# A decoder layer with a routed mixture of experts: another way to route, and half of W2 multiplied in whole fp32

**Trace summary.** One profiled execution on the slowest core, in us unless ns is written; L12 is line 12 of the kernel. 1 busy time (PEld: TensorE's weight loads), 2 busy tenths in 40 slices (PEclk: granted clock), 3 DMA queues, 4 the chain that ended last, 5 costly groups with the idle time before them and its releaser, 6 DMA issues.

```text
span 2606.0 us, 41235 instructions
## 1 busy us (share of the span) xinstructions
PE 2311.8 (89%) x10796; PEld 1794.8 (69%) x10796; DVE 1658.7 (64%) x2228; ACT 1409.4 (54%) x2076; POOL 824.6 (32%) x661
## 2 busy tenths in 40 slices
PE   4999999999999989989779488899999998988992
PEld 3777888987777768844644376777777777776771
DVE  6567212025455441542381488899999989988995
ACT  5168211136666551003301377788888878877883
POOL 1000000000000001000107365666676666666662
PEclk7999999999999999999679799999999999999996
DMA  6111123101011016650303389969799799899985
GB/s 245 55 47 43 50 73 112 34 25 41 33 41 57 33 54 263 224 190 10 114 8 115 100 274 359 348 157 289 211 280 332 210 295 310 269 298 327 286 263 176
DMA packets 292142, 433.31 MB, mean 166 GB/s; under 512 B 12931, under 2 KB 232348, under 8 KB 291773
## 3 DMA queue, kind: packets, MB, share of 16 engines
q1 hardware_dynamic: 247628, 268.90, 29.7%
q0 software_dynamic: 44224, 163.27, 22.6%
q10 hardware_dynamic: 208, 0.07, 0.0%
HBM read 353.35 MB, written 79.37 MB: 166 GB/s over the span
## 4 chain that ended last, share of the span: by engine, by line
PE 56%; DVE 11%; issue 10%; DMA 9%; ACTq 5%; ACT 4%; POOL 3%; DVEq 2%; SPq 0%; POOLq 0%
PE PS L767 14%; PE PS L769 13%; PE PS L768 13%; DMA W<-in_w_e_dram 7%; PE PS L974 4%; DVE W13l L1732 4%; PE PS L878 3%; PE PS L928 2%; POOL slot_table_dram L712 2%; ACTq L517 2%; ACTq L513 2%; ACT W13h L1396 2%; PE PS L906 1%; PE PS L829 1%; PE PS L1014 1%
## 5 line engine op out<-in xcount | busy, mean ns | idle before, releaser
L1732 DVE TENSOR_TENSOR W13l<-W,W13h 128x1024 fp32r<-128x1024 f32 x408 | 560.3, 1411 | 64.7 <-ACT W13h L1396 64.4
L1396 ACT ACTIVATE W13h<-W 128x1024 fp32r x408 | 418.5, 1051 | 48.2 <-DMA W<-in_w_e_dram 37.1
L767 PE MATMUL PS<-W13h,xTh 128*128 128x512 f32 x808 | 326.4, 404 | 85.2 <-DVE xTl L1732 84.9
L734 POOL TENSOR_TENSOR W2l<-W,W2h 128x1024 fp32r<-128x1024 f32 x101 | 281.3, 2785 | 135.9 <-ACT W2h L1405 133.3
L767 PE MATMUL PS<-hH,Wh 128*128 128x512 f32 x768 | 317.2, 413 | 6.4 <-DVE hL L1533 6.1
L769 PE MATMUL PS<-W13h,xTl 128*128 128x512 f32 x808 | 318.3, 394 | 0.0
L768 PE MATMUL PS<-W13l,xTh 128*128 128x512 f32 x808 | 317.7, 393 | 0.0
L769 PE MATMUL PS<-hH,Wl 128*128 128x512 f32 x768 | 301.2, 392 | 0.0
L768 PE MATMUL PS<-hL,Wh 128*128 128x512 f32 x768 | 300.6, 391 | 0.0
L767 PEld LDWEIGHTS PS<-W13h,xTh 128*128 128x128 f32 x808 | 153.4, 190 | 134.6 <-issue 105.6
L1732 DVE TENSOR_TENSOR W2l<-W,W2h 128x1024 fp32r<-128x1024 f32 x101 | 237.7, 2354 | 0.5 <-issue 0.2
(11 more groups left out here) (302 smaller groups left out, 4523.7 us busy)
## 6 DMA issues: line engine op xcount, KB each, us to landing
W<-in_w_e_dram SPq DMA_DIRECT2D x192, 1024.0 KB, 10.3
Wraw<-in_w_in_dram SPq DMA_DIRECT2D x56, 512.0 KB, 3.7
AW<-in_w_ada_dram POOLq DMA_DIRECT2D x12, 2048.0 KB, 13.5
XS<-in_x_dram SPq DMA_DIRECT2D x4, 1024.0 KB, 8.2
Wraw<-in_w_proj_rnn_dram SPq DMA_DIRECT2D x8, 512.0 KB, 3.7
gated_dram<-gateT POOLq DMA_DIRECT2D x8, 512.0 KB, 3.6
heads_hi_dram<-oTh POOLq DMA_DIRECT2D x8, 512.0 KB, 2.9
heads_lo_dram<-oTl POOLq DMA_DIRECT2D x8, 512.0 KB, 3.5
```

The costliest lines, as they stand in the source:

```text
L734: pool.tensor_tensor(W2l[1][:, :], W2[:, ds(par, 1), 1, :].rearrange("p o n -> p (o n)"), W2h[:, 1, :].bitcast(fp32), ALU.subtract).then_i ...
L767: pe.matmul(dst, lh, rh, start=first, stop=False)
L1396: act.activation(W13h[:, b, 2 * c:2 * c + 2, :], W13[:, ds(par, 1), 2 * c:2 * c + 2, :].rearrange("p o k n -> p (o k) n"), ACT.Copy)\
L1732: dve.tensor_tensor(out_, whole, exact.bitcast(fp32), ALU.subtract).then_inc(s, 1)
```

**Starting point.**

- time before, median of 3 runs (lowest to highest): 2618.25 us (2611.18 to 2619.2)
- profiled execution: its time, its span: 2607.63 us, 2606.0 us
- busy share of PE / DVE / ACT / POOL: 89% / 64% / 54% / 32%
- bytes moved by DMA: 433 MB, of them 269 MB by hardware queue 1

**Computes.**

```python
scores = sigmoid(xf @ w_router)                       # 1024 x 64
choice = scores + e_bias
grp_score = top_k(choice.reshape(T, 8, 8), 2)[0].sum(-1)
gmask = one_hot(top_k(grp_score, 4)[1], 8).sum(1) > 0 # 4 of 8 groups
choice = where(repeat(gmask, 8, axis=1), choice, -inf)
top_e = top_k(choice, 8)[1]                           # 8 experts a token
wts = scores[top_e] / (sum + 1e-20) * 2.5
# tokens sorted by expert, each expert padded to blocks of 128 slots
for block, expert e, its 128 tokens tok, their weights wt:
    hb = silu(x[tok] @ w1_e[e]) * (x[tok] @ w3_e[e])  # 1024 -> 256
    acc[tok] += (hb @ w2_e[e]) * wt                   # 256 -> 1024
out = acc + (silu(xf @ w1_s) * (xf @ w3_s)) @ w2_s    # shared expert
```

**Modification.**

- Groups and experts are picked by maxima and match_replace (which marks the found maxima in place) in place of indices and one-hot rows; the two largest of a group of 8 come from a tree of max and min over all tokens at once. The choice is one 0/1 matrix M; weights are scores times M, normalized, and stored beside each token's row in DRAM (64 more columns), so that a gather brings them along.
- The prefix counts are 8 fp32r matmuls of up to 512 columns and 8 small ones, in place of 44 fp32 ones.
- The table of slots in DRAM, its 64 scatters and its return are gone. VectorE builds for each of the 64 pairs (tile of tokens, choice) two 128x128 one-hot matrices, and TensorE multiplies them and sums them in one PSUM bank: the table of tokens. This runs between the tiles of the shared expert. The table of blocks is turned by TensorE instead of a way over DRAM.
- In the blocks only the first half of W2's rows is split. The other half of the sum is one fp32 matmul per output half, on the loaded W2. GpSimd splits nothing any more.
- W1 and W3 are loaded with eight consecutive rows to a partition (8 KB in one piece) and not one row of 1 KB in each of eight places; the transposes of the gathered rows read every eighth column instead.
- Silu and a multiplication by the weight in one VectorE instruction replace Sigmoid, two multiplications, and the scale of the output.

```diff
             def expert_up(e, b):
-                sp.dma_start(W13[:, b, :, 0:FE], a["w1_e"][0, ds(e, 1)].rearrange("o (k p) f -> p (o k) f", p=P))\
+                sp.dma_start(W13[:, b, 0, :, :], a["w1_e"][0, ds(e, 1)].rearrange("o (p k) f -> p (o k) f", p=P))\
                     .then_inc(s_up_loaded[b], 16)
-                sp.dma_start(W13[:, b, :, FE:2 * FE], a["w3_e"][0, ds(e, 1)].rearrange("o (k p) f -> p (o k) f", p=P))\
+                sp.dma_start(W13[:, b, 1, :, :], a["w3_e"][0, ds(e, 1)].rearrange("o (p k) f -> p (o k) f", p=P))\
                     .then_inc(s_up_loaded[b], 16)
...
+                sp.wait_ge(s_h2_stored[b], 16 * (TT // 2))
+            sp.wait_ge(s_h2_turned, TT)
             for b in range(2):
                 expert_up(b, b)
+            sp.wait_ge(s_weights_ready, 1)
+            sp.dma_start(h2d[0:T, D:D + NE].rearrange("(t p) e -> p t e", p=P), wd[:, :, :]).then_inc(s_weights_stored, 16)
...
-            sp.wait_ge(s_sct, 16 * TT * TOP)
-            sp.dma_start(tab[:, :, :], tabd.rearrange("(g s) c -> g s c", s=P)).then_inc(s_table_loaded, 16)
             sp.wait_ge(s_blocks_ready, 2)
-            sp.dma_start(tbd, tbi[:, :]).then_inc(s_blocks_stored, 16)
-            sp.wait_ge(s_blocks_stored, 16)
-            sp.dma_start(tbrow[:, :], tbd.rearrange("(o g) c -> o (g c)", o=1)).then_inc(s_blocks_loaded, 16)
+            sp.wait_ge(s_blocks_loaded, 1)
...
             def next_down(e, b):
                 last = blocks_to(e)
                 hold(sp, s_w2l, last)
-                hold(sp, s_w2lp, last)
+                hold(sp, ro["dn"], last + 1)
                 expert_down(e + 2, b)
...
-            pool.wait_ge(s_tb0, 16)
-            pool.wait_ge(s_slot, 1)
-            for t in range(TT):
-                for k in range(TOP):
-                    pool.indirect_dma_start(tabd, bass.IndirectOffsetOnAxis(slots[:, t * TOP + k:t * TOP + k + 1], 0),
-                                            pv[:, t, k, :], None).then_inc(s_sct, 16)
-
...
-            def down_rest(g):
-
-                par = expert_raw(pool, g)
-                hold(pool, s_w2h, 2 * g + 2)
-                pool.tensor_tensor(W2l[1][:, :], W2[:, ds(par, 1), 1, :].rearrange("p o n -> p (o n)"),
-                                   W2h[:, 1, :].bitcast(fp32), ALU.subtract).then_inc(s_w2lp, 1)
-
...
             for b in range(2):
                 pool.wait_ge(s_shared_stored[b], 16 * TT // 2)
             pool.wait_ge(s_rows_turned, 1)
+            pool.wait_ge(s_wcol, 1)
             gather(2, 0)
             pool.wait_ge(s_rows_turned, 2)
+            pool.wait_ge(s_wcol, 2)
             gather(3, 1)
-            down_rest(0)
             lq.start, lq.n = 4, 0
             with pool.Fori(0, np_) as i:
                 lq.at(i)
                 for j in range(2):
                     g = 2 * i + j + 1
                     hold(pool, s_rows_turned, g + 2)
+                    hold(pool, s_wcol, g + 2)
                     gather(g + 3, j)
-                    down_rest(g)
                     add(g - 1, j, (2 * i + j) * 16 + 32)
...
-            pe.wait_ge(s_M, TT)
-            for t in range(TT):
-                for j in range(t + 1):
-                    pe.matmul(PS[:, 0, t * NE:(t + 1) * NE], (tri if j == t else ones)[:, :], M[:, j, :],
-                              start=(j == 0), stop=(j == t))
+            pe.wait_ge(s_M, 1)
+            one = ones_r[:, :]
+            m8 = M[:, :, :].rearrange("p t e -> p (t e)")
+            pe.matmul(PS[:, 0, :], tri_r[:, :], m8, start=True, stop=False)
+            for j in range(TT - 1):
+                n = TT - 1 - j
+                pe.matmul(PS[:, 0, (j + 1) * NE:], one, M[:, j, :].rearrange("p (o e) -> p o e", o=1)
+                          .broadcast_to([P, n, NE]), start=False, stop=(j == TT - 2))
             for j in range(TT):
-                last = pe.matmul(PS[:, 1, 0:NE], ones[:, :], M[:, j, :], start=(j == 0), stop=(j == TT - 1))
+                last = pe.matmul(PS[:, 1, 0:NE], one, M[:, j, :], start=(j == 0), stop=(j == TT - 1))
             last.then_inc(s_rk, 1)
+
+            def table(t):
+                pe.wait_ge(s_hot, t + 1)
+                if t == 0:
+                    pe.wait_ge(s_sco, 1)
+                for k in range(TOP):
+                    last = pe.matmul(PS[:, 7, 0:P], ohs[:, t % 2, k, :], ohg[:, t % 2, k, :],
+                                     start=(t == 0 and k == 0), stop=(t == TT - 1 and k == TOP - 1))
+                last.then_inc(s_hot_used, 1)
+
...
@@ -1057,19 +1058,25 @@
                     pe.wait_ge(sh["ya"], t)
                     pe.wait_ge(sh["yd"], t)
                 down(sh, t, t % 2, lambda f, half: W2s[:, f, half * HALF:(half + 1) * HALF])
-            pe.wait_ge(s_table_loaded, 16)
-            pe.wait_ge(s_blocks_ready, 1)
-            for c in range(2):
-                pe.transpose(PS[:, c, 0:P], tab[:, :, c], ident[:, :]).then_inc(s_table_turned, 1)
-            pe.wait_ge(s_table_copied, 2)
-            pe.wait_ge(s_blocks_loaded, 16)
+                if 1 <= t <= 4:
+                    table(2 * t - 2)
+                    table(2 * t - 1)
+                if t == 4:
+                    pe.wait_ge(s_blocks_ready, 1)
+                    for c in range(4):
+                        last = pe.matmul(PS[0:1, 1, c * P:(c + 1) * P], tbf[:, c:c + 1], ident[:, :], start=True,
+                                         stop=True)
+                    last.then_inc(s_rows_turned_tb, 1)
+            pe.wait_ge(s_table_copied, 1)
+            pe.wait_ge(s_blocks_ready, 2)
+            pe.wait_ge(s_blocks_loaded, 1)
             np_ = pe.value_load(pendi[0:1, NE:NE + 1], min_val=1, max_val=NBLK // 2 - 1)

             def turn_rows(g, b, xg_round):
...
                 hold(pe, s_rows_gathered[b], xg_round)
                 for k in range(KT):
-                    last = pe.transpose(PS[:, k // 4, (k % 4) * P:(k % 4 + 1) * P], xg[:, b, k * P:(k + 1) * P],
+                    last = pe.transpose(PS[:, k // 4, (k % 4) * P:(k % 4 + 1) * P], xg[:, b, 0:D].rearrange("t (p k) -> t k p", k=KT)[:, k, :],
                                         ident[:, :])
                 last.then_inc(s_rows_turned, 1)
...
-                    last = split(PS[:, 2 + b, :], xTh[:, k, :], xTl[:, k, :], W13h[:, b, k, :], W13l[:, b, k, :],
+                    last = split(PS[:, 2 + b, :], xTh[:, k, :], xTl[:, k, :], W13h[:, b, :, k, :], W13l[:, b, :, k, :],
...
             def block_down(g):
+                par = expert_raw(pe, g)
                 hold(pe, s_hl, g + 1)
                 hold(pe, s_w2l, g + 1)
-                hold(pe, s_w2lp, g + 1)
                 hold(pe, ro["ya"], g + 1)
                 for half in range(2):
-                    n0 = half * HALF
-                    for f in range(FT):
-                        last = split(PS[:, 4 + half, :], hTh[:, f, :], hTl[:, f, :], W2h[:, f, n0:n0 + HALF],
-                                     W2l[f][:, n0:n0 + HALF], f == 0, f == FT - 1)
+                    n = slice(half * HALF, (half + 1) * HALF)
+                    split(PS[:, 4 + half, :], hTh[:, :], hTl[:, :], W2h[:, n], W2l[:, n], True, False)
+                    last = pe.matmul(PS[:, 4 + half, :], hTf[:, :],
+                                     W2[:, ds(par, 1), 1, n].rearrange("p o n -> p (o n)"), start=False, stop=True)
                 last.then_inc(ro["dn"], 1)
...
+                if t == 4:
+                    act.wait_ge(s_hot_used, TT)
+                    act.activation(tokT[:, 0:P], PS[:, 7, 0:P], ACT.Identity, bias=toff[:, 0:1])\
+                        .then_inc(s_table_copied, 1)
+                    act.wait_ge(s_rows_turned_tb, 1)
+                    act.activation(tbrow[0:1, :].rearrange("o (g c) -> o c g", c=4),
+                                   PS[0:1, 1, :].rearrange("o (c g) -> o c g", c=4), ACT.Copy).then_inc(s_blocks_loaded, 1)
...
-                for f in range(FT):
-                    act.activation(W2h[:, f, :], W2[:, ds(par, 1), f, :].rearrange("p o n -> p (o n)"), ACT.Copy)\
-                        .then_inc(s_w2h, 1)
+                act.activation(W2h[:, :], W2[:, ds(par, 1), 0, :].rearrange("p o n -> p (o n)"), ACT.Copy)\
+                    .then_inc(s_w2h, 1)
...
-                act.activation(sgr[:, :], PS[:, 2 + b, 0:FE], ACT.Sigmoid).then_inc(ro["sg"], 1)
+                act.activation(sgr[:, :], PS[:, 2 + b, 0:FE], ACT.Silu).then_inc(ro["sg"], 1)
...
             def hidden_exact(g):
                 hold(act, ro["hT"], g + 1)
-                act.activation(hTh[:, :, :].rearrange("p f n -> p (f n)"), PS[:, 6, 0:FE], ACT.Copy).then_inc(s_hh, 1)
+                act.activation(hTf[:, :], PS[:, 6, P:2 * P], ACT.Copy).then_inc(s_hh, 1)
+                act.activation(hTh[:, :], PS[:, 6, 0:P], ACT.Copy).then_inc(s_hh, 1)

             def outputs(g, b, done):
                 hold(act, ro["dn"], g + 2)
                 hold(act, ro["st"], done)
```

(201 more changed lines are left out.)

81 lines of the change are left out of this document (30 added, 51 removed).

**Effect.** The edit saved 3.7% of the run time.

The changed kernel takes 2518.8 us (median of 4 runs, 2516.1 to 2526.1) against 2617.5; the ratio is 0.9632 (95% interval 0.9604 to 0.9659), 3.7% faster and inside the range. The profiled execution spans 2514.5 us, 91.5 less than before.

What follows compares the result with a forecast made beforehand. The prediction took TensorE as the bound, in routing by the shared expert and in the loop once VectorE drops below it: 2618 - 38 (routing) - 65 (loop), start and tail unchanged, about 2513 us, 8 times in 10 within 2465 to 2570.

Steps and rivals of the forecast that it cites:

- the first block at 1425 instead of 1463 us: Routing: without scatters TensorE's shared expert is the bound; first block starts near 1425 us, about 38 us off.
- Counts and table: Routing: prefix counts and table of tokens add about 10 us to TensorE's shared-expert path.
- TensorE's wait for VectorE: Routing: 15 us of waits in the shared expert for VectorE's slots and one-hots.
- the 1418 that was written: Routing: the shared expert's last tile ends near 1418 us.
- an undisturbed block at 9.9 us: Loop: a block takes 9.9 us with small gaps, about 10.1 with DMA stalls, against 10.75 before.
- relief of VectorE from GpSimd's split: Loop: without GpSimd's split, W13l falls from 1.42 and W2l from 2.36 to 1.25 us; VectorE drops below TensorE.
- Two fp32 matmuls for six fp32r ones: Loop, TensorE: two of 0.88 us replace six of about 0.23, so 0.35 us more on about 9.3 a block.
- soften: Loop: larger pieces of W1 and W3 soften DMA stalls, but a faster loop sharpens them.
- the term of 65 us: Loop: 0.65 us off each of 101 blocks, 65 us in all.
- stalls of DMA: Loop: DMA stalls lengthen a block from 9.9 to about 10.1 us.
- A register load and strided reads: Slower rival, loop: these and fp32 matmuls cost TensorE 1 us a block without shorter waits; 2680 us; slower 0.05.
- A loop held by DMA, near 2570: Rival between forecast and slower case: DMA holds the loop, near 2570 us; no chance of its own given.

Runs made afterwards that it cites:

- the kernel with six again: Changed kernel with both halves of W2 split, twelve fp32r matmuls and no fp32 one, both rests by VectorE, none by GpSimd: 2523.2 us, ratio 0.9626.

**Why the prediction was right in its sum and wrong on where the loop's gain comes from.**

The main cause: the medians are 99 us apart and the two traces 91.5. Of these, 41 come from a path through routing without the scatters, and 47 from the loop. The loop's gain needs two things together. The usual block (the median of the 100 spacings between blocks) is 0.46 us shorter, 46 us over the loop; and W1 and W3 come in pieces of 8 KB instead of 1 KB, without which 41 of these 46 us come back as waits, since the supply of bytes holds the loop wherever experts have one block each. With that layout alone put back the kernel took 2558.7 us, ratio 0.9772 against 0.9632, about 37 us more; with W2 alone handled as before 2538.7 us, ratio 0.9688, about 15 us more. What the larger pieces would give to the kernel before, with its longer blocks, is not shown.

**Routing, right in its path.** The prediction took the 64 scatters off the path, made TensorE's shared expert the bound, and put the first block at 1425 instead of 1463 us. It came at 1422 us, 41 us earlier. Counts and table cost 9 us (10 predicted), TensorE's wait for VectorE 8.5 (15 predicted). The parts fit less well than the total: from 1318 us, 84 us of matmuls less the 16 already done, and these 25 us, give 1411 us for the end of the shared expert and not the 1418 that was written; it came at 1408.5, and the first block 13.7 us later where 7 were allowed, as TensorE waits 12.8 us there until the last tile is stored and the first weights and rows are split.

**The usual block, right in size, for another reason in the main.** The prediction put an undisturbed block at 9.9 us, by relief of VectorE from GpSimd's split; it was 10.3 before. Measured are 9.7 and 9.9 by turns. But with GpSimd splitting its half of W2 again it is 9.98, so only 0.1 of the 0.46 us came of that. W13l and W2l were put at 1.25 us each without GpSimd's split and are 1.22. Two fp32 matmuls for six fp32r ones were put at 0.35 us more a block, and the kernel with six again has its quickest blocks at 9.3 against 9.7 us.

**What made the loop faster, wrong, and with it the sum's largest term.** The prediction gave the gain to VectorE's relief from GpSimd and let the larger pieces of the loads only "soften" the waits. The step that fails is the term of 65 us: the loop gave 47, and VectorE's relief is worth 15 to 18 us of the whole (15 with W2 as before, 18 with a useless subtraction added on GpSimd, which alone stretches W13l from 1.22 to 1.67 us and costs VectorE 173 us of work in the loop). By the traces, the loop takes 1083.9 us before, 1078.0 with the new code but the old layout of the loads, 1052.6 with the new layout but the old W2, and 1036.5 with both. The new layout gives 41 us when the rest is new; the new W2 gives 16 when the rest is new; all that is new but the layout gives 6. A faster block is worth little until the bytes come faster. The sum as written, 2618 - 38 - 65, is 2515 us and not 2513; 2518.8 were measured. That it came so close with its largest term 18 us too large is in part luck: routing and the tail gave 6 us more than forecast, and the medians are 7 us further apart than the traces.

**The waits for bytes, mis-sized.** The prediction set aside 0.2 us a block for stalls of DMA, 20 us in all; blocks over the usual add 48 us (47 before, 88 with the new code and the old pieces). An expert's weights are 3.15 MB, and a block's gather and add move 1.08 MB (101.6 MB in 94 blocks on the queue of GpSimd), so an expert with one block asks for 4.2 MB in 9.8 us, 432 GB/s. In a stretch of such experts the DMA engines are full, at 372 GB/s in the mean and 432 in the plateaus; with 1 KB pieces at 353 and 386. Experts with two blocks ask for 5.3 MB in 19.6 us, 271 GB/s, and don't wait. This could have been worked out ahead from the profile of before, whose DMA row stands at 7 to 9 tenths through nearly all of the loop, with 232,348 of 292,142 packets under 2 KB, and whose full stretches move 386 GB/s.

By the Trainium skill, "DMA: Bandwidth & Descriptors", section "Why small descriptors are slow (HBM only)", each packet pays a fixed cost of about 3 cycles beside its bytes at 32 a cycle; our estimate from this is 9% more time at 1 KB and 1% at 8 KB. The traces agree in kind: in the stretch named above the plateaus differ by 12%, and over most of the loop the hardware queue takes 41.2 us of one engine for a MB with the new pieces and 44.5 with the old, 8% more, though a third of its bytes (W2) came in the same pieces of 4 KB in both.

**What bounds the loop now.** Two things by turns. With 29% of the weights' bytes left out, and every engine's work the same, the kernel took 2484.1 us (ratio 0.9484) and TensorE was busy for 98% of the loop, so in blocks that have their bytes TensorE is the bound. With 1.7 us of TensorE's work a block left out it took 2528.3 us (0.9648), no less than with it: the usual block gave 0.65 us, since VectorE's xTl then holds TensorE, and this came back as waits (121 instead of 48 us), about 33 of them as matmuls at the lower clock (0.95 against 0.99 over the loop).

**The rivals of the prediction.** A register load and strided reads that cost TensorE 1 us a block did not show: the eight transposes of a block take 1.04 us with every eighth column read and 1.03 with contiguous ones. "A loop held by DMA, near 2570" named a mechanism that is there, and had the time wrong for the larger pieces; with the new code and the old pieces 2558.7 us were measured.

**Open.** How the loop's gain divides between the W2 part, Silu with its single multiplication, and the weight taken from the gathered row was not run apart: the median block with W2 as before is 9.98 us where the kernel before has 10.34, and with the old pieces it stays at 9.92, so the layout is not what shortens it. VectorE is busy for 92% of the loop in both kernels that split half of W2 on GpSimd, and its work there is 31 us less with the new Silu and weight (964 against 996 us), as the loop is 31 us shorter. So VectorE's own smaller work likely gives these tenths of a us; no run takes it back alone.

**What to carry to other kernels.**

Before a term for a faster inner step is written down, divide the bytes that each step needs by the step's new length, for the leanest case (here an expert with one block), and set that beside the rate of the full stretches in the trace: a mean of 0.9 busy on DMA hides stretches where it is the bound. If the two are close, look at packet sizes first. And test a bound by taking work from the engine: TensorE was busy for 96% of the loop, and 1.7 us less work a block gained nothing.

**What the runs showed of the hardware.**

- One GpSimd subtraction of 128x1024 fp32 in a block raised the mean of VectorE's four subtractions from 1.22 to 1.67 us, 1.7 us of VectorE's time a block. The median stays at 1.22 and the longest takes 3.44 us: one that meets GpSimd's instruction (2.7 us) pays, and the others pay nothing. The Trainium skill, "SBUF — State Buffer", section "SBUF: two separate sides", states that GpSimd and VectorE's instructions with two inputs from SBUF take a shared port in turns, each for a whole instruction; these numbers agree.
- Loads of the same bytes in 8 KB pieces ran at plateaus of about 432 GB/s, in 1 KB pieces at about 386.
- Weight loads that read every eighth fp32 column of SBUF took 188 ns against 140 for contiguous ones, hidden behind the matmuls: eight transposes took 1.04 against 1.03 us.
- The granted clock fell after gaps in TensorE's work (in one block of the kernel without the fp32 matmuls, two gaps of 1.5 and 1.6 us, and then 0.50 of full speed for 5.9 us): matmuls of 512 columns then came every 0.43 us instead of 0.23, the level of 1.2 GHz, and from the fifteenth of the product on every 0.23 again. So a wait costs more than its length: about 41 us in that kernel, 8 in the changed one.
